# One more buffer for the experts' weight loads, and another order of the first matmul units of a conv FFN

**Trace summary.** The page is one execution under the profiler, slowest core; times in us unless marked ns, Lnnn a source line. Parts: engine busy times, 40 slices in busy tenths (PEclk is TensorE's granted clock), DMA queues, the critical chain, the costliest instruction groups (busy, mean ns, idle before and its releaser), DMA issues.

```text
span 1107.9 us, 17589 instructions
## 1 busy us (share of the span) xinstructions
PE 1080.8 (98%) x7008; PEld 793.9 (72%) x7008; DVE 616.1 (56%) x1241; ACT 401.7 (36%) x649; POOL 9.6 (1%) x23
## 2 busy tenths in 40 slices
PE   8999999999999999999999999999999999999995
PEld 5988777998899999999799974444444444444342
DVE  4999997777468888788978751111111111211112
ACT  5522336466365555556685321111111111111112
POOL 3000000000000000000000000000000000000000
PEclk9999999999999999999999999999999999999999
DMA  7554233554244767674543699999999999999994
GB/s 291 165 169 151 97 96 98 188 171 135 76 153 172 244 233 251 231 263 169 190 155 131 250 366 420 420 419 420 420 421 421 421 421 419 421 419 421 420 420 178
DMA packets 56980, 302.63 MB, mean 273 GB/s; under 512 B 6592, under 2 KB 7744, under 8 KB 32320
## 3 DMA queue, kind: packets, MB, share of 16 engines
q1 hardware_dynamic: 53712, 287.60, 67.5%
q10 hardware_dynamic: 3184, 13.87, 3.5%
HBM read 300.39 MB, written 1.05 MB: 272 GB/s over the span
## 4 chain that ended last, share of the span: by engine, by line
PE 83%; DMA 9%; DVE 4%; ACT 2%; issue 1%; SPq 0%; DVEq 0%; ACTq 0%
PE psum L1931 82%; DMA spare<-in_experts 3%; DMA arena<-in_experts 3%; DMA sq<-in_experts 2%; DVE arena L1115 1%; DMA x<-in_xT 1%; ACT w_high L638 1%; DVE w_low L1115 1%; DVE sq L1115 1%; DVE x L1115 0%; PE psum L2640 0%; DMA ring<-in_stream 0%; DVE rt L1118 0%; DVE h L1118 0%; DVE h_low L1115 0%
## 5 line engine op out<-in xcount | busy, mean ns | idle before, releaser
L1931 PE MATMUL psum<-arena 128*64 128x512 f32 (+5 forms) x1448 | 257.8, 449 | 5.9 <-DMA arena<-in_experts 2.4
L1931 PEld LDWEIGHTS psum<-arena 128*64 128x64 f32 (+2 forms) x1448 | 134.2, 161 | 130.2 <-issue 118.1
L1115 DVE TENSOR_TENSOR w_low<-ring,w_high 128x1024 fp32r<-128x1024 f32 x150 | 180.4, 1220 | 33.8 <-ACT w_high L638 33.3
L638 ACT CAST w_high<-ring 128x1024 fp32r<-128x1024 f32 x150 | 154.6, 1048 | 60.4 <-DMA ring<-in_stream 51.3
L1931 PE MATMUL psum<-h_high,w_high 128*128 128x256 f32 x528 | 150.3, 285 | 1.2 <-DVE w_low L1115 0.5
L1931 PE MATMUL psum<-h_low,w_high 128*128 128x256 f32 x528 | 148.1, 281 | 0.0
L1931 PE MATMUL psum<-h_high,w_low 128*128 128x256 f32 x528 | 148.1, 281 | 0.0
L1931 PE MATMUL psum<-y_high,w_high 128*128 128x256 f32 x480 | 134.4, 283 | 1.6 <-DVE w_low L1115 1.1
L1931 PE MATMUL psum<-y_high,w_low 128*128 128x256 f32 x480 | 133.2, 280 | 0.0
L1931 PE MATMUL psum<-y_low,w_high 128*128 128x256 f32 x480 | 129.9, 280 | 0.0
L1115 DVE TENSOR_TENSOR arena<-arena,psum 128x512 f32<-128x512 f32 (+1 forms) x31 | 19.4, 632 | 186.7 <-ACT arena L1053 185.9
(11 more groups left out here) (268 smaller groups left out, 1396.7 us busy)
## 6 DMA issues: line engine op xcount, KB each, us to landing
ring<-in_stream SPq DMA_DIRECT2D x180, 512.0 KB, 3.5
arena<-in_experts SPq DMA_DIRECT2D x85, 1024.0 KB, 26.1
parts<-in_experts SPq DMA_DIRECT2D x27, 1024.0 KB, 26.1
ring<-in_experts SPq DMA_DIRECT2D x27, 1024.0 KB, 26.1
spare<-in_experts SPq DMA_DIRECT2D x16, 1024.0 KB, 26.7
x<-in_experts SPq DMA_DIRECT2D x9, 1024.0 KB, 26.7
arena<-in_experts ACTq DMA_DIRECT2D x8, 1024.0 KB, 7.2
sq<-in_experts SPq DMA_DIRECT2D x8, 1024.0 KB, 26.4
```

The lines of the kernel that those rows point to most:

```text
L638: act.copy(wh[:, high_slot(m)], ring[:, n_ % RING]).then_inc(hi_ready, 1)
L1115: return dve.tensor_tensor(o, a, b, op)
L1931: return pe.matmul(o, a, b, start=start, stop=stop, skip_group_check=True)
```

**Old kernel.**

- median of 3 runs: 1110.39 us (1109.91 to 1113.62)
- profiled execution: 1109.65 us
- its span: 1107.9 us
- TensorE busy: 1080.8 us (98%)
- VectorE busy: 616.1 us (56%)
- ScalarE busy: 401.7 us (36%)
- chain that ended last: PE 83%, DMA 9%, DVE 4%, ACT 2%
- HBM read: 300.39 MB

**Reference program.**

```python
def conv_ffn(h, w_up, conv_w, conv_b, w_down):          # D_FF = 2816
    up = h @ w_up
    up = depthwise_conv(up, conv_w, width=3) + conv_b
    gate, val = jnp.split(up, 2, axis=-1)
    return (jax.nn.gelu(gate) * val) @ w_down
...
    x = x + rms_norm(xa, norm_xa_post[l])
    h = rms_norm(x, norm_ffn_pre[l])
    f = conv_ffn(h, ffn_w_up[l], ffn_conv_w[l], ffn_conv_b[l], ffn_w_down[l])
...
# hierarchical_moe: 32 experts, two for each token, D_FF_EXPERT = 512
    def expert_block(args):
        xblk, e = args
        hid = jax.nn.silu(xblk @ w_gate[e]) * (xblk @ w_up[e])
        return hid @ w_down[e]
```

**Modification.** Three things change. The experts' activation no longer has a buffer of its own: SiLU writes to hx, and the product with the ups is made in place there. With that and with the router's tables laid closer, 2048 columns from 6144 of the arena become a 22nd place for the experts' loads, and load 21 is issued together with load 18. In the FFN, TensorE takes three units tile by tile; the fourth, (1, 1), comes after them by itself, with the sums of squares between its halves, and the spread of the scale stands between the halves of the fifth unit, (2, 0).

```diff
-HELD = 21
+HELD = 22
...
-        lg = view(2400, TT, 36)
+        lg = view(2384, TT, 36)
...
-        xg = view(4112, KT, 2 * CAP)
-        act_ = view(5648, FE)
-        hx = view(6160, FE)
-        hT = view(6672, FE // P, 2 * CAP)
+        xg = view(4096, KT, 2 * CAP)
+        hx = view(5120, FE)
+        hT = view(5632, FE // P, 2 * CAP)
...
         held += [spare[:, n] for n in range(2)]
+        held += [view(6144, 2 * UNIT)]
...
             sp.wait_ge(lg_done, 1)
-            sp.dma_start(held[18], experts[18]).then_inc(expert_in[18], 16)
+            for s in (18, 21):
+                sp.dma_start(held[s], experts[s]).then_inc(expert_in[s], 16)
             for n in range(HELD, LOADS):
                 sp.wait_ge(expert_used, n + 1 - HELD)
...
-                act.activation(act_, psum[4][:], ACT.Silu).then_inc(silu_done, 1)
+                act.activation(hx, psum[4][:], ACT.Silu).then_inc(silu_done, 1)
...
-                tt_(hx, act_, psum[5][:], ALU.mult).then_inc(hx_ready, 1)
+                tt_(hx, hx, psum[5][:], ALU.mult).then_inc(hx_ready, 1)
...
-            first_ups = [(j, c) for j in range(2) for c in range(2)]
...
             for pair in range(0, KT, 2):
-                if pair == 6:
-                    pe.wait_ge(halved, 6)
-                    halved_sums(STAT, sq)
                 for k in range(pair, pair + 2):
                     pe.wait_ge(xg_high_in, 8 + k + 1)
-                    for j, c in first_ups:
+                    for j, c in ((0, 0), (0, 1), (1, 0)):
                         o, w_high, w_low = first_up(j, c, k)
                         mm(o, w_high, yh[:, k], k == 0 and c == 0, False)
                         mm(o, w_low, yh[:, k], False, False)
                 for k in range(pair, pair + 2):
                     pe.wait_ge(xg_low_in, 8 + k + 1)
-                    for j, c in first_ups:
+                    for j, c in ((0, 0), (0, 1), (1, 0)):
                         o, w_high, _ = first_up(j, c, k)
                         ins = mm(o, w_high, yl[:, k], False, k == KT - 1)
                         if k == KT - 1:
                             ins.then_inc(used, 1)
+
+            def up_tiles(j, c, tiles):
+                for k in tiles:
+                    o, w_high, w_low = first_up(j, c, k)
+                    ins = mm_split(o, (w_high, w_low), (yh[:, k], yl[:, k]), k == 0, k == KT - 1)
+                return ins
+
+            up_tiles(1, 1, range(0, 4))
+            pe.wait_ge(halved, 6)
+            halved_sums(STAT, sq)
+            up_tiles(1, 1, range(4, 8)).then_inc(used, 1)
...
-            norm_spread(5)
             for j in range(2, FT + 2):
                 if j < FT:
                     xb.claim(pe, ("up", j))
                     for c, key in enumerate(("fg", "fv")):
                         if c and j in BESIDE:
                             down_unit(BESIDE[j])
+                        if j == 2 and c == 0:
+                            up_tiles(2, 0, range(0, 4))
+                            norm_spread(5)
+                            up_tiles(2, 0, range(4, 8)).then_inc(used, 1)
+                            continue
                         split_tile_column(xb.bank(("up", j)), key, j, c, (yh, yl), None, 0)
```

More of the change, by code:

```diff
@@ L290, in program @@
         b_r = view(31008, 36)
-        lg = view(2400, TT, 36)
[L292 to L305, removed]
-        xg = view(4112, KT, 2 * CAP)
-        act_ = view(5648, FE)
-        hx = view(6160, FE)
-        hT = view(6672, FE // P, 2 * CAP)
+        lg = view(2384, TT, 36)
+        rsm = view(2464, TT, 16)
+        gsel = view(2496, TT, NG)
+        lsel = view(2504, 4, TT, EG)
+        lmask = view(2568, TT, NE)
+        lgrp = view(2064, TT, NG, EG)
+        sel1, sel2 = view(2632, TT, EG), view(2648, TT, EG)
+        first = view(2664, EG)
+        selw = view(2672, TT, NE)
+        selm = view(2736, TT, NE)
+        rank = view(2800, TT, MAXR * NE + 4)
+        wall = view(3064, TT, MAXR * NE + 4)
+        gat = view(3328, TT, 2 * CAP)
+        scw = view(3584, TT, 2 * CAP)
+        scwT = rounded("scatter_turned", 3840, [P, T])
+        xg = view(4096, KT, 2 * CAP)
+        hx = view(5120, FE)
+        hT = view(5632, FE // P, 2 * CAP)
         ygh, ygl = rounded("yg_high_part", 12288, [P, D]), rounded("yg_low_part", 13312, [P, D])
[L311 to L314, removed]
+        scrap = view(5120, 4, 512)
+        cnt = view(2048, 4)
+        w_slot = view(2052, 1)
+        tsum = view(2056, 2, TT)
         final_row = bbd[:].rearrange("p a b c -> p (a b c)")
```

**Outcome.** About level: a run takes 0.35% less time than it did.

| | before | after |
|---|---|---|
| median | 1110.58 us (1109.31 to 1114.97) | 1107.72 us (1105.54 to 1110.39) |
| ratio | | 0.9965 (95% interval 0.9954 to 0.9976) |
| profiled execution / its span | 1109.65 / 1107.9 us | 1109.06 / 1107.3 us |

The kernel became 0.35% faster, 3.9 us by the ratio (2.7 to 5.1), against 3.55 us forecast; the medians lie 2.9 us apart, as the times of the kernel before spread upwards (four of its 13 runs took 1113.6 to 1115.0 us, the other nine at most 1111.1 us). The two profiled executions are only 0.6 us apart, so what the change does cannot be read from this one pair.

What follows compares the result with a forecast made beforehand. The prediction took the experts' load transfers to set the late pace, so only their idle time could be won there; with the FFN's beginning, 2.45 + 1.1 = 3.55 us, from 1110.39 to 1106.8 us, range 1105.5 to 1108.6.

Steps and rivals of the forecast that it cites:

- The gap in the loads: Experts' stage: load 21, queued behind load 18, fills 2.7 us of idle transfers; every later load moves up, about 2.45 us.
- The FFN's beginning: FFN's start: ring places come free some 4 us earlier, the spread about 0.7 us later; 1.1 of 1.81 us idle won.
- TensorE runs without gaps to the FFN's end, so that this gain stays: Behind the FFN's beginning: TensorE has no gaps up to the FFN's end, so the 1.1 us won in front stays.
- The prediction's way to slower: Later spread holds conv and first down unit up by 0.8 us, load 21 wins nothing: 1111.2 us; chance of slower 0.04.

**Why the prediction's sum held, and which step of it was wrong.**

The prediction counted two gains: one load's transfer, 2.45 us, by filling a gap in the experts' loads, and 1.1 us at the FFN's beginning, which would stay to its end. Together 3.55 us; measured 3.9 us (ratio 0.9965, 0.9954 to 0.9976). That the two are this close is in part luck: the first term was too large, and the second came about in another way than was forecast.

**Main cause.** Both parts of the change win. With the 22nd place alone the kernel was 3.0 us faster (1.0 to 5.0), with the FFN's order alone 1.9 us (0.6 to 3.1). By the traces the place is worth 1.6 us, which with the 1.9 us of the order comes to 3.5 us. The traces suggest why the FFN's order wins: the old order let TensorE wait for a load of weights (into the ring of places for dense weights) whose landing varies from execution to execution, which the new order takes off the path. No run forces that load to be late or early, so this reason is read from the traces and not tested.

**The gap in the loads: right in mechanism, too large in size.** The prediction said that load 21 fills transfers that stand idle until TensorE has used the first place, and that every later load then comes one load earlier. From the first issue into a freed place to the tile of load 187, the last one that TensorE waits for, the kernels with 21 places took 422.55 us (mean of five profiles, 422.25 to 423.15), those with load 21 issued early 420.96 us (four profiles, 420.59 to 421.27). With 22 places but load 21 held back until the first use it was 422.46 us. So the early issue is what counts, and it is worth 1.6 us, not 2.45. The other 0.8 to 0.9 us are lost in the first 9 us: the second load into a freed place lands 8.7 to 8.9 us after the first issue with load 21 early, and 7.4 to 8.3 us after it with 21 places. Why is not settled. Part of the gap lies behind the first issue: in the change the share of busy transfers rose from 0.59 to 0.87 in the 4 us ahead of it and stayed at 0.72 in the 4 us behind it. But in two of the four kernels it was 0.92 and 0.87 there too, and their stretches, 421.27 and 420.75 us, are no shorter.

**The FFN's beginning: right in size at the place that was read, by another sum.** The forecast was that of 1.81 us of idle time 1.1 would be won, since the ring's places come free earlier but the spread of the norm's scale comes later. Measured from the FFN's first matmul, the first down unit starts after 22.97 us instead of 23.99, 1.02 us earlier. The waits for the squares (0.40 us) and for the first hidden tile, the first down unit's input (0.27 us), are gone; the wait for a weight's low part went from 1.14 to 1.31 us, since it now hangs on the later spread instead of the ring load. So only 0.50 us of idle time are won. The rest comes mostly from the stops themselves, which cost more than their idle time: the wait of 0.27 us put 0.55 us between two starts that are otherwise 0.12 us apart, the one of 0.40 us put 0.68 us.

**"TensorE runs without gaps to the FFN's end, so that this gain stays": this step fell.** TensorE did run without gaps, but not at the same pace. In the profile that the prediction read, the 1404 matmuls behind the first down unit took 165.00 us, 117.5 ns each; in the change 118.8 ns each, without a gap in either. Against that one execution the new FFN is 0.8 us longer (197.92 against 197.15 us), not 1.1 us shorter. Nor is the pace fixed for one kernel: from start to start the FFN's first 72 matmuls came 118.6, 117.3 and 118.8 ns apart in three executions of the unchanged one.

**What turned it into a gain again.** That execution of before was not typical: it took 1109.65 us, where the median of 35 timed runs of the same kernel is 1111.48 us. In two more profiles of the unchanged kernel the FFN took 201.04 and 200.92 us. In the first of the two the load of the next unit of weights took 6.32 us to land instead of 5.17, TensorE stood idle for 2.31 us instead of 1.14, and behind this wait its granted clock was 0.69 from 348 to 352 us (0.50, the lower of its two levels, from 350 us on), so that matmuls came 0.21 us apart instead of 0.12. The Trainium skill ("TensorE: Matmul & The Clock Gate", "What's actually happening") has two levels of this clock, 1.2 and 2.4 GHz; the trace agrees, 0.21 us is nearly twice 0.12. With the new order the three units that are taken together end some 4 us earlier (the ring load is issued at 334.9 instead of 339.3 us), ScalarE never waits for that load, and the FFN took 197.84 to 197.92 us in all three profiles in which nothing was added to it. So the order wins 3.0 to 3.2 us over some executions, at the same pace and nearly all of it ahead of the first down unit, and loses 0.6 to 0.8 us against others (1.0 us won ahead of that unit, 1.8 us lost behind it by the pace). The timed runs put the mean at 1.9 us and fit this: with the new order alone 12 runs lie between 1109.48 and 1112.15 us, where 35 of the kernel before lie between 1109.09 and 1115.85 us. The Trainium skill ("DMA: Bandwidth & Descriptors", "Rules for kernel authors") advises to issue a transfer early and to wait for it late, so that its fixed cost overlaps with work; the traces agree, and show a second value of it: in the change another of these loads took 7.1 us to land, and ScalarE did not wait for it either.

**The prediction's way to slower** was that the later spread would hold up the first down unit by 0.8 us. The spread did come later, 13.81 us after the FFN's first matmul instead of 13.08, but ScalarE no longer waited 1.93 us for the ring load ahead of the same chain, and the unit started earlier in every profile of the new order.

**Open.** What decides between 117.5 and 118.8 ns is not known. It is not the order of the program alone, since the unchanged kernel ran at 117.5 in one profile and at the slower pace in another two, and not the presence of a stall before the first down unit alone: with stalls of 0.38, 0.71 and 1.40 us put there the pace was 118.8 ns. Both profiles at 117.5 ns had the old order and a stall of 0.24 to 0.27 us, and that pair is not excluded. How often the unchanged kernel's ring load is late was seen in a few profiles only, so that the mean of 1.9 us rests on the timed runs.

**What to carry to other kernels.**

A place for one more early load can win no more than the time in which the transfers stand idle around the first use, and here it won 1.6 of 2.7 us; look for that gap in the windows before looking for memory. A wait that hangs on a transfer's landing can differ from execution to execution, here from 5.2 to 6.4 us between issue and landing: read it in more than one profile before pricing its removal, and count what the idle time does to the clock behind it. A stretch that is 100% busy can still differ by a per cent between two executions, so divide its length by its number of instructions before booking a gain through it.

**What the runs showed of the hardware that was not expected.**

- The same matmuls (128x128 weights, 256 columns), back to back at full granted clock, ran at 117.5 ns in two profiles and at 118.8 ns in eight (117.33 and 118.67 ns from start to start), each time unchanged to the end of a stretch of 1404. One execution can hold both: in the first profile of the unchanged kernel the FFN's first 72 matmuls came 118.6 ns apart from start to start and those of the long stretch 117.3 ns. With the 22nd place alone the first 72 came 120.0 ns apart.
- A 512 KB load, issued after some microseconds without any transfer and with others right behind it, landed after 5.17 us in one execution and after 6.21 and 6.32 us in two others of the same kernel.
- An idle time of TensorE of 2.2 to 2.3 us was followed by the lower level of its clock in two profiles (granted clock 0.69 and 0.67 from 348 to 352 us); in another profile one of 2.44 us, with a second one of 1.40 us behind it, was not (1.00 in that stretch).
